# A two-block transformer kernel: norm steps moved to a later unit, the query norm moved into the exponential

## The edit

- `later` now begins a norm at step 3 of the second unit of the next section and ends it (spread and scale) at step 10 of that unit; evacuations are held until then. The norm of the memory and the norm of branch C keep the old places (`at_once`).
- For these norms, except the one that also collects a second sum (`fold`), GpSimd no longer adds the last tile of squares to `acc`; TensorE sums `acc` and that tile in one accumulation.
- The query tiles `qc` of branch C keep no normalised copy: the inverse root stays as one number per query and head in `den`, and is multiplied into the row maximum and given to the exponential as its scale. The factor 1/8 goes into the keys. The ring `den` has 12 buffers in place of 8, and a pair of heads may begin one stage earlier.
- The stage that looks up the relative-position biases (`bias_tables`) begins two stages later; the branches A and B share one buffer for their scale.
- At the end VectorE multiplies three tiles of the output in one instruction.

```diff
-    deferred, pending, at13, after_unit = [], [], [], []
+    deferred, pending, at3, at10, at13, after_unit = [], [], [], [], [], []
...
+    def run_all(fs):
+        while fs:
+            fs.pop(0)()
...
             for k in range(nk):
+                if n == 3:
+                    run_all(at3)
+                if n == 10:
+                    run_all(at10)
                 if n == 8:
                     run_deferred()
                     step_bg()
...
-    tA, tB, dens = Ring(range(2)), Ring(range(4)), Ring(range(8))
+    tA, tB, dens = Ring(range(2)), Ring(range(4)), Ring(range(12))
...
         give(acc, tick("t_sums", n))
+        if kind == "plain" and n != "mix":
+            give("tS", ("t_sums", at["t_sums", n]))
...
     def later(begin, end):
+
+        held["evac"] = True
+
+        def first():
+            b = begin()
+
+            def second():
+                end(b)
+                held["evac"] = False
+                run_pending()
+            at10.append(second)
+        after_unit.append(lambda: at3.append(first))
+
+    def at_once(begin, end):
         kept = {}
 
         def first():
...
                 if o == 0:
                     take("acc", "acc", st)
-                square(st, o)
+                if o == KT - 1 and not fold:
+                    take("tS", "tS", st, o)
+                    tick("a_sq", st, o)
+                else:
+                    square(st, o)
...
         if i == 2:
-            later(mem_begin, mem_end)
+            at_once(mem_begin, mem_end)
...
         while (held["s1"] >= 1 or dens.spare() < 4 or not has("a_v", *v) or not (bias or sS.spare() >= 2)
-               or not all(has("g_proj", *x) or has("v_rdone", *x) for x in qk)):
+               or not all(has("g_proj", *x) or has("v_rdone", *x) or has("g_rope", *x, 1) and x[0] == "qc" for x in qk)):
             yield
         held["s1"] += 1
         ds = [dens.grab() for _ in hds]
+        dq = None if bias else qden[qk[0][1]]
...
             else:
+                tick("v_max", *hd, 0)
                 tick("v_max", *hd, 1)
             for n_ in range(3 if sink else 2):
                 tick("a_exp", *hd, n_)
             if not bias:
                 give(("bS", j), ("a_exp", at["a_exp", *hd, 1]))
+        if dq is not None:
+            give(("den", dq), ("a_exp", at["a_exp", *hds[1], 1]))
+            dens.held.discard(dq)
...
     def bias_tables():
         step("t5", 0)
+        yield
+        yield
         yield
         step("t5", 1)
...
                     tick("g_rope", *key, 0)
                     give(("tG", s), tick("g_rope", *key, 1))
+                    if name == "qc":
+                        qden[l, i] = d
+                        return
                     yield
                     step("rope", key, 3, s, d, gcol, scale)
...
             yield
             b = norm_begin((l, br), "accs%d" % j, "branch")
             yield
-            norm_end(b, "rB%d" % j)
+            norm_end(b, "rB1")
             for i in range(4):
                 key = (l, br, i)
-                step("branch", key, j, slot + i)
+                step("branch", key, slot + i)
                 tick("v_branch", *key)
                 out_tile(slot + i, key)
                 if i == 1:
                     yield
+            give("rB1", ("v_branch", at["v_branch", l, br, 3]))
...
             elif t >= 26:
-                ev = rope_tile("kc2", t - 26, G_QK2 + 2 + l, 1.0)
+                ev = rope_tile("kc2", t - 26, G_QK2 + 2 + l, 64.0 ** -0.5)
             elif t >= 18:
-                ev = rope_tile("qc", t - 18, G_QK2 + l, 64.0 ** -0.5)
+                ev = rope_tile("qc", t - 18, G_QK2 + l, None)
...
-        later(lambda l=l: norm_begin((l, "C"), "accs0", "branch"), branch_end)
+        at_once(lambda l=l: norm_begin((l, "C"), "accs0", "branch"), branch_end)
...
         step("out", c)
         for o in range(4 * c, 4 * c + 4):
             take("xw%d" % o, "xw", "out", o)
-            tick("g_out" if o % 4 == 3 else "v_out", o)
+        tick("v_out", c)
+        tick("g_out", c)
...
-                else:
+                elif n in ("gm", "mix"):
                     w.wait_ge(S.g_acc, at["g_acc", n, 3 if n == "gm" else KT - 1])
                     token_sums(acc, ones[:, 0:1], 1).then_inc(S.t_sums)
+                else:
+                    w.wait_ge(S.g_acc, at["g_acc", n, KT - 2])
+                    w.wait_ge(S.a_sq, at["a_sq", n, KT - 1])
+                    for q in range(2):
+                        mm(bM[:, T + q:T + q + 1], acc[:, q * P:(q + 1) * P], ones[:, 0:1], True, False)
+                        t = mm(bM[:, T + q:T + q + 1], tS[:, q * P:(q + 1) * P], ones[:, 0:1], False, True)
+                    t.then_inc(S.t_sums)
 
...
-                    if what[0] in ("qc", "kc2"):
+                    if what[0] == "qc":
+                        w.wait_ge(S.g_rope, at["g_rope", *what, 1])
+                    elif what[0] == "kc2":
                         w.wait_ge(S.v_rdone, at["v_rdone", *what])
...
                     w.wait_ge(S.v_max, at["v_max", *hd, 1])
                     for qt in range(2):
+                        scale = 1.0 if dq is None else den[dq][:, 2 * qt + b:2 * qt + b + 1]
                         eng.activation(sS[s][:, qt, :], bS[b][:, qt * T:(qt + 1) * T], ACT.Exp, bias=nm[:, qt:qt + 1],
-                                       accum_out=dn[:, qt:qt + 1]).then_inc(S.a_exp)
+                                       scale=scale, accum_out=dn[:, qt:qt + 1]).then_inc(S.a_exp)
 
             def out_tile(slot, key, src, **kw):
...
                     eng.tensor_reduce(nm, bS[b].rearrange("p (a b) -> p a b", a=2), AX_X, ALU.max,
                                       negate=True).then_inc(S.v_max)
+                    if dq is not None:
+                        l, _, i, j = hd
+                        r = den[dq][:, 0:4].rearrange("p (q h) -> p h q", h=2)[:, j, :]
+                        w.wait_ge(S.g_pow, at["g_pow", "qc", (l, i)])
+                        w.wait_ge(S.v_max, at["v_max", *hd, 0])
+                        tt(nm, nm, r, ALU.mult).then_inc(S.v_max)
...
                 elif kind == "out":
-                    for o in range(4 * key[0], 4 * key[0] + 3):
-                        w.wait_ge(S.v_norm, at["v_norm", "fin"])
+                    c = key[0]
+                    w.wait_ge(S.v_norm, at["v_norm", "fin"])
+                    for o in range(4 * c, 4 * c + 3):
                         let_go(w, "xw", "out", o)
-                        tt(xr[:, o, :], xr[:, o, :], rT[:, :], ALU.mult).then_inc(S.v_out)
+                    x = xr[:, 4 * c:4 * c + 3, :]
+                    tt(x, x, rT[:, :].unsqueeze(1).broadcast_to([P, 3, T]), ALU.mult).then_inc(S.v_out)
 
         @block.gpsimd
         def _(eng):
...
                     let_go(w, "acc", st)
-                add_up(acc, (st, o), o == 0)
+                if o < KT - 1 or fold:
+                    add_up(acc, (st, o), o == 0)
```

More of the change, by code:

```diff
@@ L59, in __init__ @@
         self.steps, self.count, self.at = [], Counter(), {}
-        self.freed, self.free = {}, {}
+        self.freed, self.free, self.taken = {}, {}, set()
     def step(self, *what):
@@ L70, in take @@
     def take(self, buf, *who):
+        if buf in ("bM", "bO", "bP"):
+            assert buf not in self.taken, (buf, who)
+            self.taken.add(buf)
         self.free[who] = self.freed.get(buf, [])
     def give(self, buf, *tokens):
+        self.taken.discard(buf)
         self.freed[buf] = list(tokens)
@@ L875, in prob_ticks @@
         dens.held.discard(d)
-    sS_of = {}
+    sS_of, qden = {}, {}
     def turn_head(hd, pt, j):
@@ L949, in two_heads @@
                 take(("S", s), "S", *hd)
-        step("score2", pr, tuple(sS_of[hd] for hd in hds), tuple(ds), bias, sink)
+        step("score2", pr, tuple(sS_of[hd] for hd in hds), tuple(ds), bias, sink, dq)
         for j, (hd, d) in enumerate(zip(hds, ds)):
@@ L1262, in make_plan @@
     run_at13()
-    while after_unit:
-        after_unit.pop(0)()
+    run_all(after_unit)
+    run_all(at3)
+    run_all(at10)
     for c in range(4):
@@ L1305, in program @@
         sP = [sb(f"sP{i}", [P, 2, T]) for i in range(3)]
-        den = [sb(f"den{i}", [P, 12]) for i in range(8)]
+        den = [sb(f"den{i}", [P, 12]) for i in range(12)]
         ps = ctx.enter_context(nc.psum_tensor("ps", [P, 8, 512], F32))
@@ L1360, in program @@
             accs = [s2(f"accs{i}", [P, T]) for i in range(3)]
-            rB = [s2(f"rB{i}", [P, T]) for i in range(3)]
+            rB = [s2(f"rB{i}", [P, T]) for i in range(2)]
             sS += [s2(f"sS{i}", [P, 2, T]) for i in range(3, 6)]
@@ L1373, in program @@
                  "vx": vx, "vsl": vsl, "vc2": vc2, "vb": vb, "va": va}
-        norms = {"rT": rT, "rM": rM, "acc": acc, "rB0": rB[0], "rB1": rB[1], "rB2": rB[2]}
+        norms = {"rT": rT, "rM": rM, "acc": acc, "rB0": rB[0], "rB1": rB[1]}
         sums_of = {"acc": acc, "mem": acc}
```

(20 more changed lines are left out.)

## The computation

```python
def first_block(...):
    x = x + concat([out_a, out_b, out_c]) @ w_out          # gating, dilated and sparse attention
    h = rms_norm(x, norm_xattn);  q = h @ xattn_wq         # keys and values from rms_norm(mem)
    x = x + softmax(q @ k.T * scale) @ v @ xattn_wo
    h = rms_norm(x, norm_mlp)
    x = x + square(relu(h @ w_up)) @ w_down
    return rms_norm(x, final_norm)

def axial_global_attention(q, k, v, q_gain, k_gain):       # branch C of the second block
    q = axial_rope(rmsnorm(q, q_gain), ang_row, ang_col)
    k = axial_rope(rmsnorm(k, k_gain), ang_row, ang_col)
    s = einsum(q, k) * 64 ** -0.5
    return einsum(softmax(s), v)

def second_block(x, ...):
    for l in range(2):
        h = rmsnorm(x, norm_mix[l])
        qa, ka, va, qb, kb, vb, qc, kc, vc = split(h @ w_in[l])
        oa = window_attention(qa, ka, va, a_sink[l], t5_table)
        ob = neighborhood_attention(qb, kb, vb, b_rpb[l])
        oc = axial_global_attention(qc, kc, vc, c_q_gain[l], c_k_gain[l])
        mix = concat([rmsnorm(oa), rmsnorm(ob), rmsnorm(oc)])     # each with its gain
        x = x + mix @ w_o[l]
        h = rmsnorm(x, norm_mlp[l])
        x = x + square(relu(h @ w_up[l])) @ w_down[l]
    return rmsnorm(x, norm_final)
```

## Baseline

| | before |
|---|---|
| time, median of 3 | 3445.22 us (3439.78 to 3448.91) |
| the profiled execution | 3443.14 us, span 3441.3 us |
| TensorE (PE) busy | 3348.3 us, 97% |
| VectorE (DVE) busy | 2143.2 us, 62% |
| ScalarE (ACT) busy | 1635.2 us, 48% |
| GpSimd (POOL) busy | 948.2 us, 28% |
| mean granted clock of TensorE | 0.986 of full speed |
| chain that ended last | PE 83%, issue 5%, DVE 5%, ACT 4%, POOL 3% |

### Profiler output for the unedited kernel

The page is one execution under the profiler, slowest core; times in us unless marked ns, Lnnn a source line. Parts: engine busy times, 40 slices in busy tenths (PEclk is TensorE's granted clock), DMA queues, the critical chain, the costliest instruction groups (busy, mean ns, idle before and its releaser), DMA issues.

```text
span 3441.3 us, 49219 instructions
## 1 busy us (share of the span) xinstructions
PE 3348.3 (97%) x19390; PEld 2899.1 (84%) x19390; DVE 2143.2 (62%) x3021; ACT 1635.2 (48%) x2747; POOL 948.2 (28%) x898
## 2 busy tenths in 40 slices
PE   7998998999999999999999999999999999999998
PEld 6886887888888888778888888888877888888887
DVE  5465576665467555767775457655677776557654
ACT  5354454444444444555544444444554544444443
POOL 3122252220022223236431013222325532013222
PEclk9998999999999999999999999999999999999999
DMA  6542453665555554354555555555355555555553
GB/s 214 189 157 74 135 191 119 229 209 190 187 188 193 189 191 150 131 158 160 184 189 196 188 187 189 196 188 177 124 162 159 178 190 195 187 187 190 196 187 138
DMA packets 187133, 605.59 MB, mean 176 GB/s; under 512 B 36469, under 2 KB 41317, under 8 KB 186902
## 3 DMA queue, kind: packets, MB, share of 16 engines
q1 hardware_dynamic: 186902, 602.44, 52.4%
HBM read 600.13 MB, written 8.00 MB: 177 GB/s over the span
## 4 chain that ended last, share of the span: by engine, by line
PE 83%; issue 5%; DVE 5%; ACT 4%; POOL 3%; DMA 0%; SPq 0%; DVEq 0%; POOLq 0%; ACTq 0%
PE ps L1531 82%; DVE wl L2097 2%; ACT wh L1857 1%; POOL acc L2424 1%; PE ps L1534 1%; ACT sS L1943 1%; DVE sS L2101 0%; ACT tA L1857 0%; POOL xr L2424 0%; ACT tS L1862 0%; DVE xr L2097 0%; ACT x L1857 0%; DVE sS L2108 0%; POOL sS L2424 0%; POOL tB L2424 0%
## 5 line engine op out<-in xcount | busy, mean ns | idle before, releaser
L1531 PE MATMUL ps<-x,wh 128*128 128x512 f32 x4752 | 1687.0, 399 | 0.5 <-issue 0.5
L2097 DVE TENSOR_TENSOR wl<-wt,wh 128x1024 fp32r<-128x1024 f32 x1098 | 1445.0, 1350 | 279.3 <-ACT wh L1857 264.8
L1531 PE MATMUL ps<-x,wl 128*128 128x256 f32 x4752 | 1332.9, 280 | 0.0
L1857 ACT ACTIVATE wh<-wt 128x1024 fp32r<-128x1024 f32 x1098 | 1107.9, 1052 | 172.0 <-PE ps L1531 158.8
L1531 PEld LDWEIGHTS ps<-x,wh 128*128 128x128 f32 x4752 | 897.9, 189 | 208.2 <-issue 3.2
L1531 PE MATMUL ps<-ua,wh 128*128 128x512 f32 (+1 forms) x2560 | 889.9, 392 | 35.7 <-DVE ua L2105 11.3
L1531 PEld LDWEIGHTS ps<-x,wl 128*128 128x128 f32 x4752 | 903.1, 190 | 0.5
L2097 DVE TENSOR_TENSOR tB<-ps,tA 128x256 f32<-128x256 f32 x497 | 209.3, 424 | 860.0 <-ACT tA L1857 858.3
L1531 PE MATMUL ps<-ua,wl 128*128 128x256 f32 x2496 | 702.7, 282 | 0.0
L1857 ACT ACTIVATE tA<-ps 128x256 f32<-128x256 f32 x497 | 189.2, 383 | 1068.8 <-PE ps L1531 1063.3
L1531 PEld LDWEIGHTS ps<-ua,wh 128*128 128x128 f32 x2560 | 480.0, 189 | 145.8 <-DVE wl L2097 18.4
(11 more groups left out here) (219 smaller groups left out, 1661.4 us busy)
## 6 DMA issues: line engine op xcount, KB each, us to landing
wt<-in_w_up SPq DMA_DIRECT2D x384, 512.0 KB, 4.0
wt<-in_w_down SPq DMA_DIRECT2D x384, 512.0 KB, 4.5
wt<-in_w_in SPq DMA_DIRECT2D x202, 512.0 KB, 4.3
wt<-in_w_o SPq DMA_DIRECT2D x64, 512.0 KB, 4.3
wt<-in_w_out SPq DMA_DIRECT2D x32, 512.0 KB, 4.5
wt<-in_wkv SPq DMA_DIRECT2D x16, 512.0 KB, 5.8
wt<-in_cw SPq DMA_DIRECT2D x8, 512.0 KB, 3.9
wt<-in_wq SPq DMA_DIRECT2D x8, 512.0 KB, 4.3
```

Source lines behind the costliest of these rows:

```text
L1531: return eng.matmul(o, l, r, start=start, stop=stop, skip_group_check=True)
L1857: return eng.activation(o, i, ACT.Copy, **kw)
L2097: return eng.tensor_tensor(o, a, b, op)
```

## Forecast, written ahead of the run

It took TensorE to bound the kernel, idle under 100 us of the span. The terms 11 + 2.5 + 5 + 2 - 3 gave about 17 us, so 3428 us, between 3417 and 3440.

## On the chip

Change in run time: -0.49%.

| | before | after |
|---|---|---|
| time, median of 5 runs each | 3445.22 us (3439.78 to 3450.86) | 3427.99 us (3423.26 to 3431.76) |
| ratio to the kernel before, 95% interval | | 0.9951 [0.9934, 0.9969] |
| span of the profiled execution | 3441.3 us | 3426.2 us |

What follows compares the result with a forecast made beforehand.

Steps and rivals of the forecast that it cites:

- the small parts: Beside the moved norms and query norm: the end about 2 us together; later tables and shared buffer nothing by themselves.
- The pauses at the norms: TensorE's idle windows around four norms and a like place in the second layer: nearly all goes, about 11 us gained.
- split work at this place: At 580 us, ahead of the first MLP: some split work of the last tiles stays in the way of TensorE.
- the prediction's own way to the other side: Held evacuations crowd ScalarE and VectorE, delay weight splits at each norm 2 to 3 us, push attention back: about 3450 us.
- The clock at the norms: Two norm windows with granted clock 0.81 and 0.86: shorter pauses give back another 2 to 3 us.
- The query norm: In branch C's exponential scale: four spreads fewer for each of 16 tiles; 64 spreads are worth about 5 us.
- The cross-attention: After its norm only four units remain; holding the first evacuation exposes one more attention stage, about 3 us lost.
- The end: One 0.72 us addition of squares leaves the chain and twelve products become four long ones: about 2 us together.

## Looking back

### Why the total came out as predicted and most of its terms did not

**The main cause is the query norm leaving TensorE, not the norms moved in time.** With the query norm alone put back, the kernel takes 3443.14 us, a ratio of 0.9995 [0.9981, 1.0008] to the kernel before: the gain is gone. With the norms of the residual stream alone put back, it takes 3429.63 us, 0.9955 [0.994, 0.9971], against 0.9951 [0.9934, 0.9969] with all of the change: the gain stays. With both put back it takes 3443.78 us, 0.9982 [0.9974, 0.9991]. (Each ratio is to runs of the kernel before from the same rounds, whose medians were 3445.22 us for the whole change, 3447.22 us for either part put back and 3450.07 us for both.) By these ratios the query norm is worth 0.27 to 0.44%, 9 to 15 us; the later norms are worth nothing (from 1 us gained to 5 us lost); the small parts are worth 6 us [3 to 9].

The two layers of the second block show it in the trace. The windows run between the starts of the same weight splits (405th to 493rd and 753rd to 843rd), at which TensorE has reached the same matmul in every profile, and hold a layer's first norm, projections, attention and output projection (length, then busy us and instructions by engine; the first figure is TensorE). Both layers of the kernel before:

```profile
1307.81:1646.71 338.90, 327.95 (x1987) 270.72 (x1987) 235.56 (x449) 178.41 (x389) 140.81 (x155) 0.98 0.47 149
2370.89:2707.24 336.35, 329.08 (x2011) 271.61 (x2011) 233.33 (x434) 182.00 (x396) 144.00 (x156) 0.99 0.48 153
```

The changed kernel:

```profile
1301.98:1641.13 339.15, 325.08 (x1923) 268.65 (x1923) 237.44 (x457) 179.85 (x389) 142.50 (x155) 0.98 0.47 149
2364.50:2694.78 330.28, 322.46 (x1951) 267.41 (x1951) 234.49 (x442) 183.54 (x396) 144.72 (x155) 1.00 0.50 156
```

The changed kernel with the norms put back:

```profile
1302.65:1635.00 332.35, 320.87 (x1923) 265.27 (x1923) 237.68 (x456) 180.09 (x389) 145.13 (x155) 0.99 0.48 152
2359.04:2689.08 330.04, 324.51 (x1951) 268.80 (x1951) 234.26 (x443) 183.53 (x396) 144.73 (x155) 0.99 0.49 156
```

The changed kernel with the norms and the query norm put back:

```profile
1310.27:1649.41 339.14, 327.90 (x1987) 270.66 (x1987) 235.42 (x448) 178.42 (x389) 142.13 (x155) 0.98 0.47 149
2376.64:2713.03 336.39, 329.35 (x2015) 272.02 (x2015) 232.56 (x435) 181.85 (x396) 140.47 (x155) 0.99 0.48 154
```

The changed kernel with the second key tile one stage later:

```profile
1308.00:1638.40 330.40, 319.75 (x1923) 264.70 (x1923) 237.17 (x456) 179.87 (x389) 143.77 (x155) 0.99 0.48 153
2361.57:2690.56 328.99, 322.48 (x1951) 267.34 (x1951) 234.60 (x442) 183.54 (x396) 145.06 (x155) 1.00 0.49 157
```

Each layer loses 60 to 64 records of TensorE. With the norms at their old place both layers then become shorter: 662.4 us together, against 675.5 us with the norms at their old place and the query norm back as well. These two kernels differ in the query norm alone. Of the 13.1 us, TensorE's busy time is 11.9 us (time at the lower clock included) and its pauses are 1.3 us. With the later norms layer 1 gains nothing at all, 338.90 to 339.15 us, and with one key tile moved it does.

Point by point:

- **The pauses at the norms, predicted at 11 us: wrong.** The step taken was that a pause disappears when its wait is moved behind more matmuls. Only the pauses at the cross-attention's norm and at the two MLP norms of the layers went, 1.3 to 1.4 us each. And 0.7 to 0.9 us of each goes without the move, as GpSimd no longer adds the last squares: with the norms put back, 0.5 us is left at each of those MLP norms. Ahead of the first MLP VectorE's queue waits 4.25 us for a DMA of the sinks, and TensorE now waits for the last tile of `x` behind that copy and two weight splits. The stretch of four weight splits there has 3.6 us without TensorE before and 3.1 after, but 2.4 with the norms put back, so the move lost time there. The prediction had allowed for split work at this place, with under 2 us. That the DMA holds the pause is read from the chain of waits; no run moved it. Ahead of layer 1 the pause moved into a new one: the two key tiles are evacuated in one unit, their rotary work goes in step, and each stage has one PSUM bank, so TensorE waits 1.7 us until VectorE has read the first tile's rotated product and 1.8 us until it has read the first tile's spread. While it waits, VectorE does a weight split (0.75 us) and two rescalings (0.87 us) that stand ahead in its queue, as the chain of waits of the changed kernel shows:

```profile
1334.90 0.75 DVE wl L2152
1335.65 0.38 issue
1336.03 0.87 DVE xr L2160 x2
1336.90 0.34 DVE kc L2160
1337.24 0.14 issue
```

  With the second tile one stage later, and nothing else changed, both of these waits are gone (a wait of 1.2 us at a transpose comes in their place) and the layers take 10 us less in the trace; the gain in the time, 0.9947 [0.9925, 0.9968] against 0.9951, is not clear. Layer 2 had no such pause ahead of it before, and shows both new waits after, 0.9 and 1.0 us. The held evacuations were the prediction's own way to the other side; it saw them in the weight splits, and they came back through two tiles in one stage and one bank.
- **The clock at the norms, predicted to give back 2 to 3 us: it gave back nothing that the runs show.** The kernel before shows the lower clock (1.2 GHz) three times in layer 1, for 6.8, 3.4 and 3.4 us, at pauses of 3.8 (in three pieces), 2.7 and 2.0 us; the changed kernel four times for 3.4 us, 13.7 us again, two of them right behind the new pauses. With the second key tile later it is 3.4 us in all. At the start of the first MLP the profile of the changed kernel shows none behind the pause, where the kernel before shows 6.8 and, in its second profile, 3.4 us. But the three other kernels with the later norms show 6.8 to 10.2 us there, so the move does not account for it.
- **The query norm, predicted at 5 us: the mechanism was right, the size was not.** The sum took four spreads (matmuls that lay the inverse root over the partitions) a query tile from the code and the busy time of forty records from the trace. A float32 matmul of this kind leaves two records, so forty were five tiles, not ten. The whole trace gives 13.1 us busy for 160 records before and 2.6 us for 32 after, so 10.5 us. With only the 64 spreads put back on TensorE and nothing reading them, the kernel takes 3439.06 us, ratio 0.9974 [0.9964, 0.9983] (the kernel before took 3450.07 us in the same rounds): by that, TensorE's own work is about half of the query norm's worth. This is a rough figure, as the interval overlaps that of the changed kernel and the spreads put back wait 2.1 us once for a bank. The Trainium skill, "FP8 and Floating Point Precision", section "TensorE Precision Notes", says that true float32 takes four passes through the array; no run here shows the passes, the trace shows two records for one such matmul.
- **What is left of the query norm, up to 7 us, is not settled.** With the spreads back but unread, the time lies 0.21% under that with the whole query norm back, and TensorE's idle time in the layers is 18.6 against 21.2 us. The shorter chain ahead of the scores is the likeliest reason. The traces point to one place: TensorE's longest wait for a copied attention tile is 2.4 to 2.7 us in each layer of the four profiles with the whole query norm, with 3.4 us at the lower clock behind it in six of these eight layers; it is 1.3 to 1.5 us in the four profiles without, and the lower clock never follows. The shorter chain was not tried alone, and the intervals are nearly as wide as the difference.
- **The cross-attention, predicted at 3 us lost: wrong.** The step was that holding the first evacuation exposes one more stage of attention, at the price of the longest wait for a copied attention tile, 2.7 us. All six such waits of the kernel before lie in the two layers, none in the cross-attention. With the later norms one such wait does come there, of 1.0 us, and the norm's pause of 1.3 us goes. From the first matmul of the cross-attention to the first of the MLP it is 73.7 to 73.8 us in the two profiles of the kernel before, 73.5 with the norms put back, and 73.2 to 73.3 in the four kernels with the later norms. So 3 us lost were 0.4 us gained.
- **The end, predicted at 2 us: right** (1.7 us in the trace).

So the sum landed on the total by luck. The norms, 11 + 2.5 - 3 us in the sum, gave nearly nothing; the query norm, 5 us in the sum, gave 9 to 15; and the small parts gave some 4 us more than was put down for them.

### What to carry to other kernels

Ask of each pause which queue makes the wait, and move the wait only if the cause does not move along with it: a queue held up by another engine or a DMA shows up again at the next instruction that needs it. When evacuations are held and then let go together, look for what now runs in step on one bank. To price instructions that go away, take the group of the whole trace and divide by the number of times that the code runs them, which gives the records per run at once. To compare stretches of two traces, cut at instructions of the engine that bounds the kernel: cut at the 135th weight split, which VectorE starts when TensorE has 2647 records behind it before and 2634 after, the cross-attention seems to grow from 69.4 to 72.2 us, with the same idle time of TensorE (11.7 and 12.0 us).

### What the runs showed of the hardware

- The same instructions in the same order took between 494.4 and 502.9 us in the first stretch, up to the cross-attention, in eight profiles. From the 31st to the 37th weight split, with no pause of TensorE, one profile took 29.2 us with 3.4 us at the lower clock, another 34.0 with 13.7; the two profiles of the kernel before show 10.2 and 13.7 us there. The Trainium skill, "TensorE: Matmul & The Clock Gate", section "What's actually happening", says that the number of slow matmuls of one and the same kernel differs from run to run; the traces agree. A gain of a few us needs the cut by sections or many runs: one pair of profiles put 2.7 us of 15 where nothing had changed.
- The clock does not explain all of it. From the first matmul of layer 1's MLP to the first of layer 2, the two profiles of the kernel before took 713.1 and 716.5 us, with 1.4 and 1.3 us of pauses and a granted clock of 1.00 in both.
- One VectorE product over three tiles of 256 columns took 1346 ns, 449 ns a tile, where single ones took 591 ns in the mean at the same place; by busy time, without their overlap, it is 0.43 against 0.52 us a tile.
